# Leaving out TensorE's filler products of the identity in a two-layer hybrid trunk with routed experts

## The diff under test

Every call of `keep_warm` is taken out, and the function with them: 10 products ahead of the first norm, 2, 16, 18 and 18 in the four norms (16 of the third ahead of its transposes), 2, 2 and 5 in the router and 6 ahead of the gather.

```diff
@@ norm_turn(n)
                 if n:
                     pe.wait_ge(a_read[0], [0, MIX_A // 2, (MIX_A + FFN_A) // 2, MOE_A_USES][n])
-                if n == 2:
-                    keep_warm(16)
                 for i in range(NT):
...
                     for k in range(KD):
                         if n % 2 and i == 0 and k == 4:
 
-                            keep_warm(6)
                             pe.wait_ge(h_ready, 2 * n)
...
-                    if i == 0:
-                        keep_warm((2, 10, 2, 12)[n])
@@
-            def keep_warm(n):
-
-
-                for _ in range(n):
-                    pe.matmul(bank[0][:, 0:P], ident[:, :], ident[:, :], start=True, stop=True)
-
 
             pe.wait_ge(consts, 2)
-            keep_warm(10)
             norm_turn(0)
...
             norm_turn(3)
-            keep_warm(2)
...
             ins.then_inc(logitsT_made, 1)
-            keep_warm(2)
             pe.wait_ge(logitsT_read, 1)
...
             ins.then_inc(logits_made, 1)
-            keep_warm(5)
...
             pe.matmul(bank[2][:, 32:40], ones1, chosen[:, 1, 0:NE], start=False, stop=True).then_inc(total_made, 1)
-            keep_warm(6)
             pe.wait_ge(tok_lo_s, 2)
```

## The computation

```python
def rms_norm(x, g):
    xf = x.astype(jnp.float32)
    y = xf * lax.rsqrt(jnp.mean(xf * xf, axis=-1, keepdims=True) + EPS)
    return (y * g.astype(jnp.float32)).astype(x.dtype)

def swiglu(x, wg, wu, wd):
    return (jax.nn.silu(x @ wg) * (x @ wu)) @ wd

def moe_swiglu(x, router, wg, wu, wd):
    b, s, d = x.shape
    t = x.reshape(b * s, d)
    logits = jnp.dot(t, router, preferred_element_type=jnp.float32)
    top_v, top_i = lax.top_k(logits, TOP_K)
    top_w = jax.nn.softmax(top_v, axis=-1)
    combine = jnp.sum(jax.nn.one_hot(top_i, N_EXPERTS, dtype=jnp.float32) * top_w[..., None], axis=1)
    ...
    for e in range(N_EXPERTS):
        out = out + combine[:, e:e + 1] * swiglu(t, wg[e], wu[e], wd[e])
    return out.reshape(b, s, d)

def reference(x, ...):
    h = x
    for layer in range(DEPTH):
        xn = rms_norm(h, mix_norm_g[layer])
        a = xn @ w_in[layer]
        ...   # y_conv, y_sgu, y_attn: convolution, spatial gating and chunked attention on columns of a
        g = jax.nn.sigmoid(a[..., o3:] + b_gate[layer])
        merged = (g[..., :D_MODEL] * y_conv + g[..., D_MODEL:2 * D_MODEL] * y_sgu
                  + g[..., 2 * D_MODEL:] * y_attn)
        h = h + merged @ w_out[layer]
        xn = rms_norm(h, ffn_norm_g[layer])
        if layer % 2 == 0:
            h = h + swiglu(xn, ffn_w_gate[i], ffn_w_up[i], ffn_w_down[i])
        else:
            h = h + moe_swiglu(xn, moe_router[i], moe_w_gate[i], moe_w_up[i], moe_w_down[i])
    return rms_norm(h, final_norm_g)
```

## Where the time went without the edit

| what | value |
|---|---|
| time, median of 3 runs | 1672.89 us (1671.17 to 1673.23) |
| profiled execution: its time / its span | 1672.82 / 1671.2 us |
| mean granted TensorE clock | 0.992 |
| TensorE busy (matmuls) | 1636.0 us, 98% |
| VectorE / ScalarE / GpSimd busy | 1399.1 / 1161.0 / 178.3 us |
| HBM, mean over the span | 288 GB/s |
| chain that ended last | PE 90%, DVE 7%, ACT 1%, issue 1% |

### Profiler output for the unedited kernel

One profiled execution on the slowest core, in us unless ns is written; L12 is line 12 of the kernel. 1 busy time (PEld: TensorE's weight loads), 2 busy tenths in 40 slices (PEclk: granted clock), 3 DMA queues, 4 the chain that ended last, 5 costly groups with the idle time before them and its releaser, 6 DMA issues.

```text
span 1671.2 us, 27896 instructions
## 1 busy us (share of the span) xinstructions
PE 1636.0 (98%) x9226; PEld 1427.1 (85%) x9226; DVE 1399.1 (84%) x1687; ACT 1161.0 (69%) x1455; POOL 178.3 (11%) x161
## 2 busy tenths in 40 slices
PE   8899999999998999999999999999999999999996
PEld 8889999999898999788888888888888888888885
DVE  7998766555689976698999999998989998999997
ACT  5676544444466754388888887888888888888884
POOL 1534000000033421000000000000000000000101
PEclk9999999999999999999999999999999999999998
DMA  9865656666575456499999999999999999999993
GB/s 301 219 175 152 198 156 189 186 181 186 146 182 150 140 152 203 151 337 391 376 390 381 368 392 381 369 384 390 374 382 382 373 381 377 389 371 381 392 392 126
DMA packets 319817, 482.40 MB, mean 289 GB/s; under 512 B 15056, under 2 KB 162544, under 8 KB 319744
## 3 DMA queue, kind: packets, MB, share of 16 engines
q1 hardware_dynamic: 314752, 464.58, 80.2%
q0 software_dynamic: 4992, 16.88, 3.0%
HBM read 474.71 MB, written 6.69 MB: 288 GB/s over the span
## 4 chain that ended last, share of the span: by engine, by line
PE 90%; DVE 7%; ACT 1%; issue 1%; POOL 0%; DMA 0%; DVEq 0%; SPq 0%; ACTq 0%; POOLq 0%
PE bank L1227 29%; PE bank L1229 28%; PE bank L1228 28%; DVE wlo L699 2%; DVE cacc L808 2%; PE bank L1482 1%; PE bank L1336 1%; PE bank L1356 0%; DVE root L730 0%; DVE h L783 0%; ACT whi L415 0%; PE bank L1346 0%; PE bank L1474 0%; DVE rms L732 0%; POOL xn L1768 0%
## 5 line engine op out<-in xcount | busy, mean ns | idle before, releaser
L699 DVE TENSOR_TENSOR wlo<-raw,whi 128x1024 fp32r<-128x1024 f32 x882 | 1058.4, 1232 | 201.7 <-ACT whi L415 190.6
L415 ACT ACTIVATE whi<-raw 128x1024 fp32r<-128x1024 f32 x882 | 927.3, 1060 | 293.7 <-PE bank L1229 284.3
L1227 PE MATMUL bank<-whi,br_ab 128*128 128x512 f32 x968 | 382.7, 395 | 1.3 <-DVE br_ab L1003 1.1
L1229 PE MATMUL bank<-whi,br_ab 128*128 128x512 f32 x968 | 377.9, 390 | 0.0
L1228 PE MATMUL bank<-wlo,br_ab 128*128 128x512 f32 x968 | 377.2, 390 | 0.0
L1227 PE MATMUL bank<-x_hi,whi 128*128 128x256 f32 x1056 | 303.8, 288 | 12.8 <-DVE wlo L699 9.9
L1228 PE MATMUL bank<-x_lo,whi 128*128 128x256 f32 x1056 | 300.5, 285 | 0.0
L1229 PE MATMUL bank<-x_hi,wlo 128*128 128x256 f32 x1056 | 300.4, 284 | 0.0
L1227 PEld LDWEIGHTS bank<-x_hi,whi 128*128 128x128 f32 x1056 | 204.2, 193 | 16.9 <-DVE wlo L699 11.3
L1229 PEld LDWEIGHTS bank<-whi,br_ab 128*128 128x128 f32 x968 | 182.1, 188 | 38.7
L1227 PEld LDWEIGHTS bank<-whi,br_ab 128*128 128x128 f32 x968 | 182.3, 188 | 37.5 <-issue 1.9
(11 more groups left out here) (241 smaller groups left out, 1299.9 us busy)
## 6 DMA issues: line engine op xcount, KB each, us to landing
raw<-in_moe_w_gate_dram SPq DMA_DIRECT2D x224, 512.0 KB, 5.6
raw<-in_moe_w_up_dram SPq DMA_DIRECT2D x224, 512.0 KB, 6.3
raw<-in_moe_w_down_dram SPq DMA_DIRECT2D x224, 512.0 KB, 5.5
raw<-in_w_in_dram SPq DMA_DIRECT2D x104, 512.0 KB, 4.0
raw<-in_ffn_w_gate_dram SPq DMA_DIRECT2D x22, 512.0 KB, 3.9
raw<-in_ffn_w_up_dram SPq DMA_DIRECT2D x22, 512.0 KB, 3.9
raw<-in_ffn_w_down_dram SPq DMA_DIRECT2D x22, 512.0 KB, 3.5
raw<-in_w_out_dram SPq DMA_DIRECT2D x16, 512.0 KB, 4.1
```

Of the source, the lines that this page charges most:

```text
L415: act.activation(whi[:, u % SPLIT, :], raw[:, u % RAW, :], ACT.Copy).then_inc(hi_made, 1)
L699: dve.tensor_tensor(wlo[:, u % SPLIT, :], raw[:, u % RAW, :], whi[:, u % SPLIT, :], ALU.subtract).then_inc(lo_made, 1)
L1227: pe.matmul(out_ap, a[0], b[0], start=first, stop=False)
L1229: return pe.matmul(out_ap, a[1], b[0], start=False, stop=last)
```

## Forecast, written ahead of the run

TensorE was taken to set the end, with 90% of the span on the chain of waits. Losses of 10.5 us less gains of 1.5 gave +9 us, about 1 perhaps swallowed: 1681 us, between 1675 and 1687.

## Timing with the edit

About level: a run takes 0.31% more time than it did.

| what | before | all fills out |
|---|---|---|
| time, median of 8 runs each | 1672.11 us (1670.45 to 1673.23) | 1676.90 us (1676.52 to 1678.07) |
| ratio to before | | 1.0031, 95% interval 1.0020 to 1.0041 |
| profiled execution: its time / its span | 1672.82 / 1671.2 us | 1676.52 / 1674.8 us |
| mean granted clock | 0.992 | 0.986 |
| TensorE busy | 1636.0 us | 1624.3 us |

The kernel is slower by 4.8 us, 0.31%, although TensorE is busy 12 us less. The time lies inside the stated range of 1675 to 1687 us, near its lower end; 1681 was forecast.

What follows compares the result with a forecast made beforehand.

Steps and rivals of the forecast that it cites:

- An idle TensorE loses its clock, and pays behind the gap: Gaps emptied of fills: work behind them runs at 1.2 GHz, as where about 5 us of half-speed work cost 2.5 us.
- First norm: a late wake-up costs 2 us: First norm at the start: a loss of 2 us, since only the first transposes at 8.94 start to wake TensorE.
- Second norm: 1.5 us: Second norm: a 3.3 us gap appears and costs 1.5 us, though the clock may not fall.
- Third norm: 2.5 us: Third norm, idle nearly 4.9 us before the transposes: loses 2.5 us, 0.9 of transposes and 1.6 of first products.
- Fourth norm, logits product, gather and first expert: 4.5 us: Behind the fourth norm: 4.5 us lost; transposes 0.9, logits product up to 3.6, gather and first expert the rest.
- Gains of 1.5 us: Fills removed before the gather save about 1 us, the two products between the first norm's transposes about 0.5.
- VectorE-bound stretches swallow 1 us: Later in each layer, stretches bound by VectorE may hide about 1 us of the net loss.

## Afterwards

### Why the prediction was right in direction and too large

The main cause of the rise: without the 13 filler products in the router and ahead of the gather TensorE is sparse there (busy 1.73 of 4 us, against 3.61 before), and its clock then stands at the 1.2 GHz level (0.50) instead of the 2.4 GHz level (1.00) for about 13.7 us, so that gather and first expert products, which are on the chain of waits, run at half rate. Taking out these 13 alone made the kernel 0.17% slower (0.08% to 0.26%), 1674.65 us against 1672.12; putting them alone back into the kernel with all 79 out brought it from 1676.90 us (ratio 1.0031) to 1672.60 us (1.0005). So they are the largest part by both ways, about half of the loss by the one and nearly all by the other. The gather's 32 records took 6.9 us instead of 3.9; with the 13 alone out they took 7.1, and 3.9 to 4.4 us in every kernel that kept the 13, whatever else was out.

The 13 do not always stop the clock from falling. In three of the six traces that have them it fell in this stage too, for about 3.4 us each time: in the kernel before at the start of the experts, in two others from the fill ahead of the gather into it. In both traces without them it was low for about 13.7 us. What the runs show is thus that the fills shorten the slow stretch or do away with it; why it lasts so much longer without them, while TensorE is busy 10.8 of the 12 us from 700 to 712, is left open, and so is which of the 13 it takes.

Point by point:

- *An idle TensorE loses its clock, and pays behind the gap.* Right. The kernel before shows it in each mixing, with 0.56 and 0.50 granted in the 5 us behind a wait of about 4.7 us; after the change the second norm (idle 3.37 us), the third (4.78 us) and the fourth (3.90 us) did the same, and the granted clock was 0.50 in 4 us behind the first and the last of them and 0.61 behind the third norm's. The Trainium skill, on the page "TensorE: Matmul & The Clock Gate", section "HAM oscillation — how this bites in real kernels", tells of the same pattern, where each wait for data puts the clock down for the work behind it. By that rule, the trace agrees.

- *First norm: a late wake-up costs 2 us.* This step failed: the loss is not there. With all out the first product started at 13.09 us, 0.78 us sooner than before, and only the first four matmuls of it ran at half rate, mostly 0.21 us apart. With the start's 12 fills alone out the time was 1672.68 us against 1672.12, a ratio of 1.0005 (0.9996 to 1.0014), no different from before. Half-speed transposes need only 3.7 us for both tiles. The 0.78 us are no firm gain either: in the four traces with the start's fills the first product came at 12.86, 12.97, 13.87 and 14.00 us, in the four without them at 12.97 to 13.34 us. The late two are those in which the first transposes ran at half rate and the two products between the tiles delayed the second one.

- *Second norm: 1.5 us.* Right: +0.25 us to the first product and +1.25 us behind it, +1.5 in all, in the two traces. In the trace with only the second and third norm empty it was 1.9 us.

- *Third norm: 2.5 us.* This term was mis-sized as much as that of the first norm: +0.16 us in the trace. The clock did fall, but it was back when the first product started at 451.52 us; the half-speed transposes of both tiles ran into one block of 3.64 us, most of which VectorE's second tile would have cost anyway. The prediction had added 0.9 us of transposes as if nothing stood beside them, and 1.6 us of slow products that did not come. They can come: with the start, the second and the third norm empty and the rest kept, one traced execution had the lower clock from 449.5 to 456.3 us and lost 1.4 us behind this norm. The Trainium skill, on the page "TensorE: Matmul & The Clock Gate", section "Part 4: PE-mode transpose", says that the full clock does not engage for transposes in that mode. Here 16 transposes alone (the trace names them MATMUL and does not tell the mode) stood between the idle 4.78 us and products at full rate, and the clock was back; if they ran in that mode, the measurement says otherwise.

- *Fourth norm, logits product, gather and first expert: 4.5 us.* The sum was too small by 0.9 and its parts differ: the stage of transposes and logits product lost 1.3 us (the product itself 1.2, from 3.61 to 4.78, not up to 3.6), the gather 3.0 us, the first expert 1.1 us, together 5.4. The clock was up again in the middle of the logits product, and it fell a second time behind the router, which without its fills has only a few small products. The prediction had put the larger part on the logits product (0.9 and up to 3.6 us, which left next to nothing for the rest); the traces put it on the gather.

- *Gains of 1.5 us.* Right for the gather: its stage of routing became 0.87 us shorter, and as much with the 13 alone out. The 0.78 us at the start are not the fills' by what stands above.

- *VectorE-bound stretches swallow 1 us.* This is not to be seen. In the two traces the stages between differ by 0.02 us or less: from the first product of each mixing to the end of its wait of about 4.7 us, and from its spatial-gating products to the next norm's transposes.

- *What was not in the sum.* Each mixing has a wait of its own of about 4.7 us, which no fill covers, and after the change the slow stretch behind it, up to the first spatial-gating product, cost less: 0.51 us in the first mixing, which is no more than the spread of that stage (70.58 to 71.53 us over eight traces, with and without fills), and 1.01 us in the second, where the granted clock over 516 to 521 us was 0.50 before and 0.66 after. In the second mixing three of four kernels without fills in the third norm took 69.2 to 69.4 us, the four with them 70.05 to 70.22, and the fourth kernel without them 71.57. The clock tells the difference: it was low for about 3.5 us there in the three short ones and about 6.8 us in the five others, and the longest had in addition 1.4 us of slow products ahead of the wait, left from the third norm. In the first mixing both lengths occur with fills and without. Why a fall is short or long is left open. And the kernel before pays itself for a short fall of the clock at the start of the experts: in its profiled execution it took 15.32 us from the first expert product to the first turned block, where the traces of the five other kernels that keep the 13 have 13.7. So a group whose removal moves that fall looks free: with the fourth norm's fills alone out the logits product was slower, yet the time was 1671.77 us.

The forecast of 8 us net (2 + 1.5 + 2.5 + 4.5 of losses, 1.5 of gains, 1 swallowed) against 3.6 us between the two traces comes apart so: 2.3 us less on the first norm (-0.8 found for 2 - 0.5), 2.3 less on the third, 1.5 less behind the waits of the two mixings, 0.3 less at the end; and 1.0 more on the last stage (5.4 - 0.9 found for 4.5 - 1) and 1.0 more for what was not swallowed.

The same kernel differs by some microseconds from one execution to the next (1669.75 to 1673.44 us over 62 runs of the kernel before). One execution of each kernel was traced, so the cause is argued, not shown: the slow stretches do not fall on the same instructions each time. The first eight transposes took 1.10 us or 1.97 us in kernels with the same start. The Trainium skill says of the start, on the page "TensorE: Matmul & The Clock Gate", in "What's actually happening", that the number of slow matmuls varies from run to run of the same kernel with the phase of the monitor. By that, the traces agree as far as they go.

### What to carry to other kernels

A filler product is worth its place where TensorE is sparse just ahead of work that is both TensorE-bound and on the chain: here 13 of 79 carried most of the value (4.3 of 4.8 us when put back alone, 2.5 us when taken out alone), and the 66 others together measured within the noise. Price a fall of the clock by what runs behind it that nothing else paces, and look for where the clock would fall a second time and for how long it stays down; transposes and products that wait for another engine anyway cost little at half rate. When single groups measure nothing, put one group back into the kernel that has none as well: a loss can be hidden by a fall of the clock that was there before and is gone, and it shows better from the empty side.

### What the runs showed of the hardware that was not expected

- The clock fell without one long idle gap: at 696 to 700 us TensorE had waits of only 0.51, 1.32, 0.38 and 0.33 us with small products of 8 columns between them, and the gather behind it ran at 0.53 and 0.50.
- Falls of very different length: about 3.4 us at the start of the experts in the kernel before, about 13.7 us with all fills out, though TensorE was busy 3.89, 3.03 and 3.88 us of the three stretches of 4 us there.
- Behind 4.78 us of idle time TensorE did nothing but sixteen float32 transposes, 3.64 us in all, and the products at 451.52 us started at full rate; in one other execution, behind 4.75 us of idle time and the same sixteen, they started at half rate. Behind eight transposes of 1.97 us in the second norm the products still ran at half rate from 253.53 to about 256.4 us.
